# A hybrid mixer and expert layer: two modulation chunks moved from behind the output product into the input stage

## The diff under test

Modulation chunks 10 and 11 join the late list, and the first two of that list (4 and 5) go behind the second and third input chunk; so the six places further back hold chunks 6 to 11. Behind the output chunks the shared weights follow at once, in the ring slot that the branch projections held. The first fixed expert's gate and up weights are issued behind the second output chunk, the second expert's (in one go) behind the shared weights, and the third's behind the shared expert's down weights and the first expert's. VectorE's forget-gate work for the first direction is split in two, so that the first modulation row can be finished between the halves.

```diff
-ADA_LATE = [4, 5, 6, 7, 8, 9]
-ADA_LAST = [10, 11]
-ADA_ROWS = ADA_LATE + ADA_LAST
+ADA_LATE = [4, 5, 6, 7, 8, 9, 10, 11]
+ADA_SOON = 2
-MIDDLE = ([("in", c) for c in IN_ORDER[:6]]
-          + [chunk for c, a in zip(IN_ORDER[6:12], ADA_LATE) for chunk in (("in", c), ("ada", a))]
+MIDDLE = ([("in", c) for c in IN_ORDER[:1]]
+          + [chunk for c, a in zip(IN_ORDER[1:3], ADA_LATE) for chunk in (("in", c), ("ada", a))]
+          + [("in", c) for c in IN_ORDER[3:6]]
+          + [chunk for c, a in zip(IN_ORDER[6:12], ADA_LATE[ADA_SOON:]) for chunk in (("in", c), ("ada", a))]
           + [("in", c) for c in IN_ORDER[12:]])
-          + [("proj_fc", 0), ("proj_hgrn", 0), ("out", 0), ("out", 1)] + [("ada", c) for c in ADA_LAST]
-          + [("shared_up", 0)])
+          + [("proj_fc", 0), ("proj_hgrn", 0), ("out", 0), ("out", 1), ("shared_up", 0)])
...
-                if chunk == ("shared_up", 0):
-                    sp.wait_ge(mixer_done, 4)
-                    load_up(1, expert_of(1), parts=[0])
...
-                if chunk == ("ada", ADA_LAST[0]):
+                if chunk == ("out", 1):
                     sp.wait_ge(state_stored, 32)
                     load_up(0, expert_of(0))
...
-            load_up(1, expert_of(1), parts=[1])
-            ups([2])
+            sp.wait_ge(mixer_done, 4)
+            load_up(1, expert_of(1))
             sp.dma_start(shared_down, tiles(w_sh_down[0])).then_inc(shared_down_in, 16)
             downs([0])
+            ups([2])
             ups([3])
...
             spread(2, scale2)
             nc.gpsimd.drain().then_inc(mixer_done, 1)
-            next_bias(late)
-            for n in range(late, len(ADA_ROWS)):
-                store_row(n)
...
-            forget(0)
+            forget_values(0)
...
+                elif at == ("in", 0, 1):
+                    forget_sums(0)
                 elif at == ("in", 4, 0):
-                    forget(1)
+                    forget_values(1)
+                    forget_sums(1)
+                elif at[0] == "ada" and late < ADA_SOON:
+                    modulation_row(late)
+                    late += 1
...
             two_norms(1, [1])
-            modulation_row(late)
...
             slot_out(0, 0)
-            modulation_row(late + 1)
...
-            for c in ADA_LAST:
-                modulation(c)
...
-            pe.wait_ge(*evacuated(("ada", ADA_LAST[0])))
+            for h in range(2):
+                for g in range(G):
+                    pe.wait_ge(*evacuated(("out", h, g)))
             up(0, 0, 1)
```

More of the change, by code:

```diff
@@ L216 @@
             + [("out", h, g) for g in range(G) for h in range(2)]
-            + [("ada", c) for c in ADA_LAST]
             + [("shared", f) for f in range(2)])
@@ L520, in rotating @@
         def rotating(product):
-            own = {("ada", ADA_LAST[1]): bank[6], ("shared", 0): bank[7], ("shared", 1): bank[0]}
+            own = {("shared", 0): bank[7], ("shared", 1): bank[0]}
             if product in own:
@@ L723, in _ @@
             for m in mod_stored:
-                sp.wait_ge(m, 16 * len(ADA_ROWS) // 2)
+                sp.wait_ge(m, 16 * len(ADA_LATE) // 2)
             for g in range(G):
@@ L740, in next_bias @@
             def next_bias(n):
-                if n + 1 < len(ADA_ROWS):
+                if n + 1 < len(ADA_LATE):
                     if n >= 1:
-                        pool.wait_ge(*evacuated(("ada", ADA_ROWS[n - 1])))
+                        pool.wait_ge(*evacuated(("ada", ADA_LATE[n - 1])))
                     load_bias(n + 1)
             def store_row(n):
-                pool.wait_ge(*evacuated(("ada", ADA_ROWS[n])))
+                pool.wait_ge(*evacuated(("ada", ADA_LATE[n])))
                 nc.gpsimd.dma_start(mod_dram[:, n * BANK:(n + 1) * BANK], mod_row[:, n % 2, :]).then_inc(mod_stored[n % 2], 16)
             def load_bias(n):
-                c = ADA_ROWS[n]
+                c = ADA_LATE[n]
                 nc.gpsimd.dma_start(b_ada_sb[:, n % 2, :], b_ada[:, c * BANK:(c + 1) * BANK].rearrange("a n -> (a n)").partition_broadcast(G)).then_inc(b_ada_in[n % 2], 16)
@@ L1154, in _, with forget_values @@
             step(nc.vector.tensor_scalar(lb_one[:, :], lb[:, :], -1.0, 1.0, ALU.mult, ALU.add))
-            def forget(d):
+            def forget_values(d):
                 for h in range(2):
@@ L1168, in forget, with forget_sums @@
                 nc.vector.tensor_scalar(wide_tmp, f_all, F_MIN, LN_SPLIT, ALU.max, ALU.min).then_inc(forget_split, 1)
+            def forget_sums(d):
+                f_all = fgate[:, d, :, :].rearrange("p h t -> p (h t)")
+                log_all = decay[:, d, :, :].rearrange("p h t -> p (h t)")
                 dve.wait_ge(forget_log, d + 1)
@@ L2034, in _ @@
             nc.tensor.drain().then_inc(split_free, 1)
-            pe.wait_ge(*evacuated(("ada", ADA_LAST[1])))
             pe.wait_ge(late_counted, 1)
@@ L2062, in _ @@
             for m in mod_stored:
-                pe.wait_ge(m, 16 * len(ADA_ROWS) // 2)
+                pe.wait_ge(m, 16 * len(ADA_LATE) // 2)
             for j in range(1, TURNS):
```

## The program it belongs to

```python
mod = jax.nn.silu(cond) @ w_ada + b_ada                   # 1024 -> 6 x 1024
sh1, sc1, g1, sh2, sc2, g2 = split(mod, 6)
h = layer_norm(x) * (1 + sc1) + sh1
u = h @ w_in                                              # 1024 -> 6656, 13 chunks of 512
a, f, cv = gated_scan(u), fourier(u), short_conv(u)
merged = gate0 * (a @ w_proj_hgrn) + gate1 * (f @ w_proj_fourier) + gate2 * (cv @ w_proj_conv)
x = layer_norm(ALPHA * x + g1 * (merged @ w_out), ln1_g, ln1_b)
h = layer_norm(x) * (1 + sc2) + sh2
scores = sigmoid(h @ w_router)                            # top 8 of 64 experts
ffn = routed(h, scores, w_exp_gate, w_exp_up, w_exp_down) + shared(h, w_sh_gate, w_sh_up, w_sh_down)
x = layer_norm(ALPHA * x + g2 * ffn, ln2_g, ln2_b)
```

## Where the time went without the edit

| what | us |
|---|---|
| median of 3 runs | 855.23 |
| lowest run, highest run | 851.76, 855.34 |
| the profiled execution's own time (its span) | 851.9 |
| PE busy | 769.6 (90%) |
| DVE busy | 280.2 (33%) |
| PE busy in 64 to 92 (input stage), DMA share | 27.43 of 28, 0.43 |
| PE busy in 296 to 328 (output product), DMA share | 30.14 of 32, 0.76 |
| PE busy in 328 to 358 (router), DMA share | 26.15 of 30, 0.98 |
| PE busy in 400 to 420, DMA share | 20.00 of 20, 0.81 |
| PE busy in 600 to 700 (experts), DMA share | 98.82 of 100, 1.01 at 421 GB/s |

### One profiled run, no edit

The page is one execution under the profiler, slowest core; times in us unless marked ns, Lnnn a source line. Parts: engine busy times, 40 slices in busy tenths (PEclk is TensorE's granted clock), DMA queues, the critical chain, the costliest instruction groups (busy, mean ns, idle before and its releaser), DMA issues.

```text
span 851.9 us, 11091 instructions
## 1 busy us (share of the span) xinstructions
PE 769.6 (90%) x4311; PEld 411.3 (48%) x4311; DVE 280.2 (33%) x614; ACT 148.3 (17%) x262; POOL 39.3 (5%) x60
## 2 busy tenths in 40 slices
PE   3899999988999998999999886989999998989874
PEld 2587486443554444955534342554555352533432
DVE  3121656853621539532222121222221221212016
ACT  1133232110312012301111010111121110111103
POOL 0000032323010000000000000000000000000000
PEclk9999999999999999999999998999999999989998
DMA  9975244656675288989899999999999999999981
GB/s 333 389 244 192 104 147 168 230 199 227 231 272 208 102 307 334 385 336 422 337 422 419 422 421 420 422 420 420 421 421 420 421 421 420 422 420 420 421 338 50
DMA packets 66132, 279.56 MB, mean 328 GB/s; under 512 B 6896, under 2 KB 8960, under 8 KB 41248
## 3 DMA queue, kind: packets, MB, share of 16 engines
q1 hardware_dynamic: 62592, 272.20, 80.2%
q0 software_dynamic: 1856, 4.79, 1.7%
q10 hardware_dynamic: 1632, 1.87, 0.7%
HBM read 277.23 MB, written 1.61 MB: 327 GB/s over the span
## 4 chain that ended last, share of the span: by engine, by line
PE 57%; DMA 25%; issue 7%; DVE 3%; SPq 2%; POOL 2%; ACT 2%; PEld 1%; PEldq 1%; DVEq 0%; ACTq 0%; POOLq 0%
PE bank L1908 18%; DMA up_homes<-in_w_exp_up 12%; DMA up_extra<-in_w_exp_up 9%; PE bank L1646 9%; PE bank L1939 5%; PE bank L1639 5%; PE bank L1891 3%; PE bank L1785 3%; PE bank L1959 3%; POOL lev_k L776 2%; PE bank L1607 2%; PE bank L1812 2%; DMA up_homes<-in_w_ada 1%; DMA up_homes<-in_w_sh_up 1%; PE bank L1591 1%
## 5 line engine op out<-in xcount | busy, mean ns | idle before, releaser
L1908 PE MATMUL bank<-up_homes,x_g 128*32 128x512 f32 (+2 forms) x1072 | 201.7, 620 | 24.8 <-DMA up_extra<-in_w_exp_up 13.8
L1908 PEld LDWEIGHTS bank<-up_homes,x_g 128*32 128x32 f32 (+2 forms) x1072 | 61.5, 122 | 123.4 <-issue 122.2
L1646 PE MATMUL bank<-up_homes,down_homes 128*128 128x512 f32 x256 | 112.5, 594 | 1.7 <-issue 1.7
L1939 PE MATMUL bank<-down_homes,hid_t 128*32 128x512 f32 (+2 forms) x584 | 91.0, 595 | 1.4 <-DMA down_homes<-in_w_exp_down 0.7
L1908 PE MATMUL bank<-up_extra,x_g 128*32 128x512 f32 (+1 forms) x288 | 85.2, 636 | 4.2 <-DMA up_homes<-in_w_exp_up 4.2
L1646 PEld LDWEIGHTS bank<-up_homes,down_homes 128*128 128x128 f32 x256 | 47.6, 190 | 61.5 <-issue 61.5
L1466 DVE TENSOR_TENSOR y_lo<-bank,y_hi 128x512 fp32r<-128x512 f32 x52 | 33.8, 686 | 104.0 <-ACT y_hi L989 104.0
L1456 DVE SCALAR_TENSOR_TENSOR hid<-silu_g,slot_gate,bank 128x256 f32<-128x256 f32 x26 | 12.5, 480 | 164.9 <-ACT silu_g L994 164.9
L1639 PE MATMUL bank<-down_homes,up_homes 128*128 128x256 f32 x224 | 49.3, 380 | 0.6 <-issue 0.6
L1959 PE MATMUL bank<-y_hi,put_back 128*128 128x512 f32 x108 | 44.6, 413 | 5.2 <-DVE y_lo L1466 3.4
L1939 PEld LDWEIGHTS bank<-down_homes,hid_t 128*32 128x32 f32 (+2 forms) x584 | 25.2, 115 | 47.6 <-issue 47.6
(11 more groups left out here) (278 smaller groups left out, 821.0 us busy)
## 6 DMA issues: line engine op xcount, KB each, us to landing
up_homes<-in_w_exp_gate SPq DMA_DIRECT2D x53, 1024.0 KB, 21.4
up_homes<-in_w_exp_up SPq DMA_DIRECT2D x53, 1024.0 KB, 23.8
down_homes<-in_w_exp_down SPq DMA_DIRECT2D x53, 1024.0 KB, 24.2
up_homes<-in_w_ada SPq DMA_DIRECT2D x12, 2048.0 KB, 9.4
up_homes<-in_w_in SPq DMA_DIRECT2D x12, 2048.0 KB, 9.3
up_extra<-in_w_exp_gate SPq DMA_DIRECT2D x11, 1024.0 KB, 22.0
up_extra<-in_w_exp_up SPq DMA_DIRECT2D x11, 1024.0 KB, 25.8
down_extra<-in_w_exp_down SPq DMA_DIRECT2D x11, 1024.0 KB, 24.2
```

The lines of the kernel that those rows point to most:

```text
L1646: ins = mm(out[:, :], h_t[:, k, tok(h)], w[:, k, :], start=k == 0, stop=k == KD - 1)
L1908: yield mm(gu_bank[slots, :].rearrange("p (b n) -> p b n", b=2), x_g[:, k, st * QUAD + slots.start:st * QUAD + slots.stop], w[i][:, k], st ...
L1939: yield mm(y_bank[h][slots, :], hid_t[:, f, slots], w[i][:, f * D + h * BANK:f * D + (h + 1) * BANK], start=f == 0, stop=f == 1, **where)
```

## Expected

It took TensorE as setting the pace until about 358 us and the expert-weight stream from about 420 us. 4.4 + 1 - 5.3 us came to about 0, so it predicted 855.0 us, between 848.5 and 860.5.

## Measured

About level: a run takes 0.50% more time than it did.

The change made the kernel slightly slower: the ratio of the runs' times, after to before, is 1.0050 with a 95% interval of 1.0032 to 1.0068. The median is 856.70 us in 10 runs (855.25 to 862.17); the kernel before has 853.06 us in 10 runs taken beside them. That is 3.6 us more.

A forecast was written before the change was run, and what follows sets the result against it.

The forecast's parts named there:

- the balance of zero: Whole kernel: 4.4 us and 1 us paid in the input stage, 5.3 us gained after the output product, sum about 0.
- The price of the two chunks: Input stage: TensorE works back to back, so two modulation chunks lengthen it by their own time, 4.4 us, without weight wait.
- The broadcasts: Input stage: GpSimd's two issues, now after product 6, stand ahead of key products and add perhaps 1 us.
- the gain of the tail: After the output product: transposes start at about 338, held by the second norm; the router gains 5.1 to 5.4 us.
- the forecast's own way to the slower side: After the output product: earlier weights delay the second norm some 4 us; kernel about 860 us; chance of slower 0.18.
- The end follows the router's list: Router to end: expert stream starts in earnest only after the list, so whatever moves the router moves the end.
- The fixed weights that are now loaded sooner: Weight stream: merely loading fixed weights sooner does not move the end; no gain.

## Review

### Why the prediction was wrong

The prediction said no change (855.0 us, between 848.5 and 860.5), from 4.4 us paid for two modulation chunks in the input stage, 1 us for broadcasts, and 5.3 us gained behind the output product. The time, 856.70 us, lies in the range, but the kernel is 0.5% slower (0.32 to 0.68%), so the balance of zero was wrong. That 856.70 lies so near to 855.0 is in part luck: the forecast started from 855.23 us for the kernel before, which took 853.06 us in the ten runs beside this one.

The main cause: behind the output product the change gains only 3.1 us, because TensorE waits 2.46 us there and then runs at a granted clock of 0.57 for 8 us (1.00 is 2.4 GHz, 0.50 is 1.2 GHz); and in the input stage it pays 6.8 us. Both are read from the two traces from the same marks: from the second input chunk to the end of the output product 278.32 us became 285.15, and from there to the router's list, which lets the stream of expert weights start, 24.65 became 21.56.

- **The price of the two chunks was right.** TensorE has no slack there; it was 4.3 us late from the second chunk on, for the forecast 4.4.
- **The broadcasts were mis-sized.** Moved to an earlier place on GpSimd's queue, they cost 1.7 us instead of 1: with them put back, TensorE at 201 us was 4.3 us late and not 6.0. A further 0.8 us went to a stretch at half clock behind a wait for GpSimd, which the trace of before doesn't have. That it is a price of the change is not shown: with the two chunks left out and the input chunks in the order of before, the same stretch cost 0.7 us. So 0.8 of the 6.8 us may be chance.
- **The step that failed is the gain of the tail.** It read: the second norm (the second token group's, which the router needs last) is the bound, TensorE's transposes for it start as soon as it is done, so the router gains 5.1 to 5.4 us. The second norm did come as forecast, 10.3 us behind the output product in both kernels, so the earlier weight loads delayed nothing and the forecast's own way to the slower side did not happen. But TensorE was not ready. It waited 2.46 us for ScalarE, and after the wait the granted clock was 0.57 for 8 us, half speed for most of it. A router product of 1.97 us took 3.65, and the shared expert's products behind it 5.16 us where 3.79 is their time at full clock. The transposes started 12.3 us behind the output product, not 10. At full clock, by an estimate from these traces (5.6 us for the two steps, which took 8.4), TensorE would have been free at about 345.2 us in spite of the wait, and the half of the norm that the transposes need first was done at about 345.3. So the fallen clock is what delayed them, and its cost the prediction put at nothing, without a reason.
- **It was not ScalarE's order alone.** With ScalarE copying the first group's transposes ahead of its square root for the second group, the transposes for the second norm started 9.7 us behind the output product, as forecast. But TensorE waited 2.36 us for that norm, and the clock fell behind this wait: from the transposes to the list 11.2 us instead of 9.3. The kernel took 856.86 us, ratio 1.0036. With the modulation products gone, TensorE has some 2.4 us without work ahead of the second norm, whichever step it waits at. The wait by itself delays little, for the norm is the bound; the half clock behind it does.
- **Filled, the gain is there.** With ScalarE's order turned, the broadcasts put back and 1.9 us of the shared expert's products moved into the gap, the transposes started 9.7 us behind the output product as without the filling, the clock stayed at 1.00 up to 350 us, and from the transposes to the list it took 9.5 us instead of 12.9. The tail took 19.14 us, a gain of 5.5. The kernel took 853.21 us, ratio 1.0001 (0.9990 to 1.0011): the balance of zero that was forecast, reached only with these repairs. With the two chunks left out altogether, the tail as changed took 21.52 us, the same 3.1 us gain, so the gain is small on its own account and not because of the chunks' new place.
- **What was right.** The end follows the router's list: 4.4 us later at the list, 4.5 at the first expert set, 4.6 at the 23rd. The fixed weights that are now loaded sooner brought nothing: the DMA share of 328 to 358 us fell from 0.98 to 0.58, and the first expert set follows the list by 17.2 us, where it was 17.1.

What stays open: single traces differ by 1 to 3 us in where the clock falls, so the sums from the marks and the medians agree only to some 2 us (with ScalarE's order turned and the broadcasts put back, but nothing filled in, the trace says 3.9 us more than before and the medians 2.0). That the filling is what helped is read from one trace of each kernel; the times agree (855.02 to 853.21 us), but their intervals overlap. What decides whether the clock falls behind a given wait wasn't tried.

The Trainium skill, page "TensorE: Matmul & The Clock Gate", section "Architectural detail: the array is 16× 32×32, not 1× 128×128", says that ScalarE takes its instructions strictly in order. The trace agrees: the copies for which TensorE waited were ready at 337.1 us, when their transposes ended, and began at 338.85, behind the square root that waited for VectorE. The same page of the Trainium skill, section "What's actually happening", gives TensorE's clock two levels, the lower one after idleness. The rows here agree in the main, 0.50 (1.2 GHz) behind a wait of 2.36 us and 1.00 (2.4 GHz) behind one of 0.57 us, but behind one of 2.59 us in the kernel before it stayed at 1.00.

### What to carry to other kernels

Work that is taken out of a stage may have been the filling of a wait: list what every engine still has to do up to the next bound, and in which order, before the whole removed time is booked as gain. A wait of two or three microseconds in a row of small matmuls should be priced with the half-clock stretch that may follow, even where the wait by itself costs nothing because the bound lies elsewhere; moving other ready work into it, at no extra work, was worth 3.4 us of the tail here by the traces. Two moves that look separate (a chunk ahead, its broadcast ahead with it) each have to be looked up on the queue of the engine that issues them.

### What the runs showed that was not expected

- Behind the output product the granted clock went to about half behind waits of 2.05 us (before, ahead of the shared weights), 2.46 us (after) and 2.36 us (with ScalarE's order turned), each amid work that otherwise ran at 1.00; in the kernel with the gap filled it did so behind one of 1.34 us, next to a few very small products. Behind one of 0.57 us it stayed at 1.00.
- At one place of the input stage, behind a wait for GpSimd, it stayed at 1.00 after 2.59 us in the kernel before, and fell to 0.52 or less in the six other kernels, after waits of 2.44 to 2.86 us. So the length of the wait alone doesn't tell.
- The length of the slow stretch varies. From the second group's transposes to the list the same work took 9.27 us at full clock, 11.23 us with ScalarE's order turned, and 12.85 us with the broadcasts put back as well.
